# Top-k by repeated MAX8: two short selections taken from below, and 25 instead of 7 rounds of another selection moved into the projection stage

## The chip, the cores and the metric

One core of one Trainium2 chip runs the whole program. The metric is device time in microseconds (us), the median of three runs. The profile is of one execution on the chip, recorded by the hardware profiler. Engines: TensorE (PE in the rows, PEld its weight loads), VectorE (DVE), ScalarE (ACT), GpSimd (POOL) and SyncE (SP, which only issues DMAs).

## The reference, cut to what matters

The program is a two-layer decoder trunk over 1040 tokens (16 meta tokens and 1024 others). Layer 0 mixes by sparse attention beside a gated recurrence, layer 1 by causal pooling; each is followed by a SwiGLU. What the change touches is how the sparse attention chooses its keys:

```
score = einsum('bqhs,bqh->bqs', relu(q_idx . k_idx), w_idx)     # 16 indexer heads
score = where(key_pos <= t, score, -inf)
_, idx = top_k(score, 256)            # equal scores: the lower index wins
valid = idx <= t                      # a row with fewer than 256 causal keys picks masked ones too
# gather k and v at idx, logits with ALiBi, softmax over the valid ones
```

## The kernel before, in words

The queries are cut into nine tiles: tile 0 is the 16 meta tokens, tiles 1 to 8 have 128 queries each. Tile m sees `NKEYS[m]` keys: 16, 144, 272, 400, 528, 656, 784, 912, 1040. Tiles 0 and 1 have no more than 256 keys and need no selection. For the others the kernel doesn't gather: it turns the scores into an additive mask with 0 plus a distance term at the 256 keys chosen and -1e30 elsewhere, and attends over all keys.

A selection of 256 keys is 32 rounds on VectorE. A round is a MAX8 (the eight largest of each row into `top8`) and a match-replace (each of these eight, found in the row, overwritten by `TAKEN`, -3e38); the latter shows in the trace as a short MATCH_VALUE_LOAD and a MATCH_REPLACE8. When all rounds are done, one tensor_scalar makes the mask from what is `TAKEN`.

The program has three stages, with a barrier of all engines between them (`stage()`, line 93).

- **projection** (lines 138 to 702). One list, `order`, built at lines 234 to 270, is walked by every engine, each doing its part of an entry. It brings the input projection, the indexer's scores of tiles 2 to 8 (`sc`), and then, for the rest of the stage, only `slab` entries: slices of the projection weights, split into a high and a low float32r half. TensorE multiplies them, ScalarE empties the banks, and GpSimd makes the low half of each slab (`low`, function `split`), as soon as ScalarE has made the high half; both halves wait until TensorE has read the slab two before. VectorE has no part in the slabs. Behind the walk of `order` each engine has a tail. GpSimd's tail makes two iotas for the mask building (lines 387, 388), a distance row (389, 391), and then for each early tile, once its mask is written (`mask_done`), adds the distance (396) and selects the causal part (344). VectorE's tail is: the 32 rounds of the five early tiles 2 to 6, written as a hardware loop with all five MAX8 ahead of all five replaces and two waits a round for everything before (lines 669 to 681); the five mask writes (685); a wait for the two iotas (`iota_done`); the building of eight small masks for the recurrence (lines 687 to 693, each instruction waiting for the one before); and then the first `ROUNDS_AHEAD` rounds of the late tiles 7 and 8, 7 and 0 of them (lines 700 and 702).
- **mixers** (lines 705 to 1591). 72 steps (m, h), for nine tiles and eight heads, with attention and recurrence woven together. Each step on VectorE adds the mask to the logits of (m, h) with the row maximum (line 1450), writes a score mask of the recurrence (1517 at h = 0, else 1523), copies, adds out-projection quarters (1536), and takes what rounds of the late tiles fall on it (`late_rounds`, lines 1551 and 1563). The rounds of tile 7 not taken ahead are spread evenly over the steps from (1, 0) to (6, 3), those of tile 8 to (7, 3). TensorE's logits of a step (1185) wait for the row maximum of the step before, and the level matmuls of the recurrence (1228) wait for masks written by VectorE and for GpSimd's products (1050, 1054).
- **trunk**: the rest, some 1657 us, in which neither VectorE's selection nor its results appear.

The functions `scores_at`, `projection` and what else the diff touches:

Of the kernel before, what the change touches and what calls it, by code (L numbers as in the profile page):

```python
# [9 lines left out]
ALU = mybir.AluOpType  # L10
ACT = mybir.ActivationFunctionType

P = 128
# [6 lines left out]
HD = 64  # L20
A_WIDTH = A_HEADS * HD
Q_RANK = 256
QC = Q_RANK // P
IDX_HEADS = 16
IDX_WIDTH = IDX_HEADS * HD
TOPK = 256
# [17 lines left out]
NT = len(TILES)  # L44
# [3 lines left out]
NKEYS = [t0 + n for t0, n in TILES]  # L48
SC_OFF = [sum(NKEYS[:m]) for m in range(NT)]
SC_COLS = sum(NKEYS)  # L50
FIRST_TOPK = 2
MASKED = -1.0e30
TAKEN = -3.0e38
TAKEN_BELOW = -2.0e38
# [4 lines left out]
LATE_TILES = (NT - 2, NT - 1)  # L59
LEVELS = 7  # L60
SLOPES = [2.0 ** (-8.0 * (h + 1) / A_HEADS) for h in range(A_HEADS)]
ROUNDS_AHEAD = {NT - 2: 7, NT - 1: 0}


def scores_at(score, m, a, b):

    return score[1][:, a:b] if m == NT - 1 else score[0][:, SC_OFF[m] + a:SC_OFF[m] + b]


def dist_of(dist, m):  # L70

    return dist[:, L - NKEYS[m]:L]
# [65 lines left out]
def projection(nc, c, sem, sb, banks, ident, x, meta, w_in_v, ins, score, cqT, kaT, va, y, qz_dram, vg_dram, kiT, masks, w_qa0):  # L138
# [4 lines left out]
    IC = Q_RANK + HD + IDX_HEADS  # L143
# [30 lines left out]
    wi = sb(c, "wi", [P, NT, IDX_HEADS])  # L174
# [9 lines left out]
    relu = y[:, 0:2, :].rearrange("p m (a f) -> p (m a) f", a=2)  # L184
    qi_raw = y[:, 2, :].rearrange("p (a f t) -> p a f t", a=2, f=4)
    top8 = sb(c, "top8", [P, NT, 8])
    mark = sb(c, "round_mark", [P, 2])
    NS = NR
    stage = relu

# [8 lines left out]
    qi_psum, qi_done = sem("qi_psum"), sem("qi_done")  # L199
    ki_raw, qi_lo = sem("ki_raw"), sem("qi_lo")  # L200
    sc_psum, relu_done, acc_done = sem("sc_psum"), sem("relu_done"), sem("acc_done")
    causal_done, topk_step, mask_done, mask_all = sem("causal_done"), sem("topk_step"), sem("mask_done"), sem("mask_all")
    slab_psum, slab_out, slab_hi, slab_lo = sem("slab_psum"), sem("slab_out"), sem("slab_hi"), sem("slab_lo")
    idx_hi, idx_lo, idx_lo_pool = sem("w_idx_hi"), sem("w_idx_lo"), sem("w_idx_lo_pool")
    dist_done, placed = sem("dist_done"), sem("placed")
# [18 lines left out]
    EARLY = [m for m in TM if m not in LATE_TILES]  # L224
# [38 lines left out]
    for i, (m, _, _, _) in enumerate(units):  # L263
        order.append(("sc", i))
        at = [n for n, u in enumerate(units) if u[0] == m].index(i)
# [60 lines left out]
    @block.gpsimd  # L326
    def _(pool):
        nc.gpsimd.memset(ident[:, :], 0.0).then_inc(ident_zero, 1)
        pool.wait_ge(ident_zero, 1)
        nc.gpsimd.affine_select(out=ident[:, :], in_=ident[:, :], compare_op=ALU.not_equal, fill=1.0, base=0,  # L330
                                pattern=[[-1, P]], channel_multiplier=1).then_inc(ident_done, 1)

        for m in range(FIRST_TOPK):
            at = scores_at(score, m, 0, NKEYS[m])
            nc.gpsimd.iota(at.bitcast(I32), pattern=[[1, NKEYS[m]]], base=1 - NKEYS[m], channel_multiplier=0)\
              .then_inc(dist_done, 1)
            pool.wait_ge(dist_done, 2 * m + 1)
            nc.gpsimd.tensor_copy(at, at.bitcast(I32)).then_inc(dist_done, 1)
        pool.wait_ge(dist_done, 2 * FIRST_TOPK)

        def causal(m, signal):
            n = TILES[m][1]
            at = scores_at(score, m, NKEYS[m] - n, NKEYS[m])[0:n]
            nc.gpsimd.affine_select(out=at, in_=at, compare_op=ALU.is_ge, fill=MASKED, base=0, pattern=[[-1, n]],
                                    channel_multiplier=1).then_inc(signal, 1)

        for m in range(FIRST_TOPK):
            causal(m, mask_all)
        for i in (1, 3):
            at = slice(2 * i, 2 * i + 1)  # L350
            pool.wait_ge(idx_hi, i + 1)
            nc.gpsimd.tensor_tensor(w_idxL[:, at, :], w_idx[:, at, :], w_idxH[:, at, :].bitcast(F32), ALU.subtract)\
              .then_inc(idx_lo_pool, 1)
        pool.wait_ge(idx_lo, 4)
        pool.wait_ge(idx_lo_pool, 2)
        pool.wait_ge(mask_all, FIRST_TOPK)

        def split(j):
            pool.wait_ge(slab_hi, j + 1)
            if j >= 2:  # L360
                pool.wait_ge(slab_psum, last_unit[j - 2] + 1)
            else:
                pool.wait_ge(idx_psum, NT)
            nc.gpsimd.tensor_tensor(slabL[j % 2], slab_raw(j), slabH[j % 2].bitcast(F32), ALU.subtract).then_inc(slab_lo, 1)

        splits = 0
        for what, m, *part in order:
            if what == "qi":
                half = part[0]
                nqi = 2 * nth_q[m] + half  # L370
                pool.wait_ge(qi_done, nqi + 1)
                pool.wait_ge(slab_lo, splits)
                hi = qiT[:, m % 2, 8 * half:8 * half + 8, :].rearrange("p (f two) t -> p two f t", two=2)
                for b in range(2):
                    r, other = slice(HD * b, HD * (b + 1)), slice(HD * (1 - b), HD * (2 - b))
                    nc.gpsimd.tensor_tensor(hi[other, b], qi_raw[r, half], hi[r, b].bitcast(F32), ALU.subtract)\
                      .then_inc(qi_lo, 1)
                    pool.wait_ge(qi_lo, 2 * nqi + b + 1)
            elif what == "causal":
                pool.wait_ge(acc_done, last_of_tile[m] + 1)  # L380
                causal(m, causal_done)
                pool.wait_ge(causal_done, nth_q[m] + 1)
            elif what == "low":
                split(m)
                splits += 1
        pool.wait_ge(qi_psum, 2 * NQ)
        nc.gpsimd.iota(it_s, pattern=[[0, P]], base=0, channel_multiplier=1).then_inc(iota_done, 1)
        nc.gpsimd.iota(it_t, pattern=[[1, P]], base=0, channel_multiplier=0).then_inc(iota_done, 1)
        nc.gpsimd.iota(dist.bitcast(I32), pattern=[[1, L]], base=1 - L, channel_multiplier=0).then_inc(dist_done, 1)
        pool.wait_ge(dist_done, 2 * FIRST_TOPK + 1)  # L390
        nc.gpsimd.tensor_copy(dist, dist.bitcast(I32)).then_inc(dist_done, 1)
        pool.wait_ge(dist_done, 2 * FIRST_TOPK + 2)
        for i, m in enumerate(EARLY):
            pool.wait_ge(mask_done, i + 1)
            at = scores_at(score, m, 0, NKEYS[m])
            nc.gpsimd.tensor_tensor(at, at, dist_of(dist, m), ALU.add).then_inc(placed, 1)
            pool.wait_ge(placed, i + 1)
            causal(m, mask_all)
        pool.wait_ge(mask_all, FIRST_TOPK + len(EARLY))
        pool.wait_ge(causal_done, len(TM))  # L400
# [182 lines left out]
    def _(dve):  # L583
# [11 lines left out]
        for what, m, *part in order:  # L595
            t0, n = TILES[m] if m < NT else (None, None)
            if what == "x":
                dve.wait_ge(hT_act, m + 1)
                for half in range(2):
                    src = banks[:, x_bank(m) + half, :].rearrange("p (k t) -> p k t", k=4)[:, :, 0:n]  # L600
                    at = slice(4 * half, 4 * half + 4)
# [3 lines left out]
                if m == 0:  # L605
                    for i in range(4):
                        at = slice(2 * i + i % 2, 2 * i + 2)
# [3 lines left out]
            if what == "idx":  # L611
                dve.wait_ge(idx_psum, m + 1)
                bank = banks[0:n, 2, :]
                nc.vector.tensor_copy(cqk[0:n, m, 0:Q_RANK + HD], bank[:, 0:Q_RANK + HD])
                nc.vector.bn_stats(bn6[0:n, m, :], bank[:, Q_RANK:Q_RANK + HD])
                nc.vector.tensor_scalar(wi[0:n, m, :], bank[:, Q_RANK + HD:IC], IDX_HEADS ** -0.5 * HD ** -0.5, None,
                                        ALU.mult).then_inc(idx_dve, 1)
            if what == "stats":
                dve.wait_ge(idx_dve, m + 1)
# [13 lines left out]
            if what == "cq":  # L633
# [3 lines left out]
                bank = banks[:, 3, :]  # L637
# [11 lines left out]
            if what == "sc":  # L649
                i = m  # L650
                tile, h, a, kn = units[i]
                dve.wait_ge(relu_done, i + 1)
                at = scores_at(score, tile, a, a + kn)
# [8 lines left out]
                    nc.vector.scalar_tensor_tensor(out=at, in0=relu[:, i % NR, 0:kn], scalar=wi[:, tile, h:h + 1],  # L662
                                                   in1=at, op0=ALU.mult, op1=ALU.add).then_inc(acc_done, 1)

        NM = len(EARLY)
        FREE = 1
        dve.wait_ge(causal_done, NM)
        dve.sem_inc(topk_step, FREE)
        with dve.Fori(0, TOPK // 8) as r:
            for i, m in enumerate(EARLY):  # L670
                at = scores_at(score, m, 0, NKEYS[m])
                if i == 0:
                    dve.wait_ge(topk_step, FREE + r * (2 * NM))
                    nc.vector.memset(mark[:, 0:1], 0.0)
                nc.vector.max(top8[:, m, :], at).then_inc(topk_step, 1)
            for i, m in enumerate(EARLY):
                at = scores_at(score, m, 0, NKEYS[m])
                if i == 0:
                    dve.wait_ge(topk_step, FREE + r * (2 * NM) + NM)
                    nc.vector.memset(mark[:, 1:2], 0.0)  # L680
                nc.vector.match_replace(at, top8[:, m, :], at, TAKEN).then_inc(topk_step, 1)
        dve.wait_ge(topk_step, FREE + TOPK // 8 * 2 * NM)
        for m in EARLY:
            at = scores_at(score, m, 0, NKEYS[m])
            nc.vector.tensor_scalar(at, at, TAKEN_BELOW, MASKED, ALU.is_ge, ALU.mult).then_inc(mask_done, 1)
        dve.wait_ge(iota_done, 2)
        linked(nc.vector.tensor_tensor(xor, it_s, it_t, ALU.bitwise_xor))
        linked(nc.vector.tensor_tensor(after, it_t, it_s, ALU.is_gt))
# [5 lines left out]
        for m in LATE_TILES:  # L694
            at = scores_at(score, m, 0, NKEYS[m])
            dve.wait_ge(causal_done, nth_q[m] + 1)
            for r in range(ROUNDS_AHEAD[m]):
                if r:
# [6 lines left out]
def mixers(nc, c, sem, sb, banks, ident, x, meta, ins, score, masks, w_qa0, cqT, kaT, va, y, qz_dram, vg_dram, raw, draw):  # L705
# [125 lines left out]

    ROUNDS = {t: TOPK // 8 - ROUNDS_AHEAD[t] for t in LATE_TILES}
    LATE0 = A_HEADS
# [1552 lines left out]
```

## Time and profile before

| | us |
|---|---|
| median of three runs | 2566.35 (2563.48 to 2567.36) |
| span of the profiled execution, the only time stated for it | 2563.6 |
| TensorE busy in it | 2475.8 (97%) |
| VectorE busy | 1293.5 (50%) |
| ScalarE busy | 849.8 (33%) |
| GpSimd busy | 1064.7 (42%) |

The profile lists, for each stretch of the span, how long each engine was busy, and for each instruction or group of instructions start, duration, line of the kernel, output and inputs; in square brackets stands how long the engine sat idle before it and what ended that. Start times are microseconds from the first instruction. The projection stage reaches to about 467, the mixers to about 906, the trunk to the end. Matmul ends are modelled by the profiler, and a few records can be missing.

### The profile page before, as it was taken

How to read it: one execution, taken by the hardware profiler on the slowest of the kernel's cores; microseconds unless marked ns; L12 is line 12 of the kernel's file. 1: busy time of each engine (PE TensorE's matmuls, PEld its weight loads, DVE VectorE, ACT ScalarE, POOL GpSimd, SP SyncE). 2: the span in 40 equal slices, each digit the busy share in tenths (PEclk: the TensorE clock that was granted, in tenths of full speed). 3: DMA queues.
4: the chain of work that ended last, by engine and by line, in shares of the span. 5: the costliest groups of instructions: out<-in, count | busy, mean ns of one | idle time of the engine just before them, and what ended most of it. 6: DMA issues, size and time to landing. Idle time of an engine off the chain costs nothing.

```text
span 2563.6 us, 36221 instructions
## 1 busy us (share of the span) xinstructions
PE 2475.8 (97%) x14044; PEld 2133.9 (83%) x14044; DVE 1293.5 (50%) x2493; ACT 849.8 (33%) x1417; POOL 1064.7 (42%) x622
## 2 busy tenths in 40 slices
PE   7999999889999989999999999999999999999997
PEld 7889999768888779899998888888888888888885
DVE  6789999798886423333333332323323332232224
ACT  3685222333443223322223423322333232332222
POOL 1433113364554414444443534444444453455342
PEclk9999999899999999999999999999999999999998
DMA  4101230333333233333233323333333233334331
GB/s 138 34 18 44 91 102 24 107 109 110 101 102 104 83 103 111 112 89 87 89 99 91 90 66 108 90 107 88 86 99 91 74 115 99 94 87 116 112 95 48
DMA packets 274997, 231.39 MB, mean 90 GB/s; under 512 B 10768, under 2 KB 255568, under 8 KB 274832
## 3 DMA queue, kind: packets, MB, share of 16 engines
q1 hardware_dynamic: 266640, 220.59, 29.0%
q10 hardware_dynamic: 8192, 8.52, 0.9%
q8 instruction: 113, 1.85, 0.3%
q14 instruction: 52, 0.43, 0.1%
HBM read 215.81 MB, written 12.71 MB: 89 GB/s over the span
## 4 chain that ended last, share of the span: by engine, by line
PE 59%; ACT 1%; DMA 1%; POOL 1%; DVE 1%; issue 0%; POOLq 0%; SPq 0%; ACTq 0%; DVEq 0%
PE banks L2019 37%; PE banks L2053 19%; PE banks L2089 1%; PE banks L2067 1%; PE banks L2076 1%; PE banks L1716 0%; DMA last_draw<-in_w_down 0%; PE banks L2044 0%; PE banks L2047 0%; POOL dL L1937 0%; DMA cq_raw<-in_w_up 0%; POOL wL L1930 0%; ACT dH L2139 0%; DVE y L2270 0%; ACT hH L1726 0%
## 5 line engine op out<-in xcount | busy, mean ns | idle before, releaser
L1930 POOL TENSOR_TENSOR wL<-cq_raw,wH 128x2048 fp32r<-128x2048 f32 x87 | 405.9, 4665 | 532.3 <-ACT wH L2133 532.3
L2019 PE MATMUL banks<-hL,wH 128*128 128x512 f32 (+1 forms) x1760 | 619.2, 352 | 6.5 <-ACT hid L2148 3.8
L2019 PE MATMUL banks<-hH,wL 128*128 128x512 f32 (+1 forms) x1760 | 618.3, 351 | 0.0
L2019 PE MATMUL banks<-hH,wH 128*128 128x512 f32 (+1 forms) x1760 | 616.5, 350 | 0.0
L2244 DVE TENSOR_TENSOR hid<-hid,banks 128x512 f32<-128x512 f32 (+1 forms) x110 | 64.4, 585 | 728.4 <-PE banks L2019 624.3
L2019 PEld LDWEIGHTS banks<-hL,wH 128*128 128x128 f32 x1760 | 331.6, 188 | 55.4 <-ACT hid L2148 4.6
L2019 PEld LDWEIGHTS banks<-hH,wL 128*128 128x128 f32 x1760 | 331.6, 188 | 46.4
L2019 PEld LDWEIGHTS banks<-hH,wH 128*128 128x128 f32 x1760 | 332.2, 189 | 44.9
L1937 POOL TENSOR_TENSOR dL<-last_draw,dH 128x1024 fp32r<-128x1024 f32 x88 | 220.8, 2509 | 322.2 <-ACT dH L2139 322.1
L2270 DVE TENSOR_TENSOR y<-y,banks 128x512 f32<-128x512 f32 (+1 forms) x340 | 232.3, 686 | 195.4 <-PE banks L2053 194.4
L2053 PE MATMUL banks<-dH,hidL 128*128 128x512 f32 x704 | 279.2, 397 | 2.3 <-issue 2.3
L2053 PE MATMUL banks<-dL,hidH 128*128 128x512 f32 x704 | 277.9, 395 | 0.0
L2053 PE MATMUL banks<-dH,hidH 128*128 128x512 f32 x704 | 277.5, 394 | 0.0
L2139 ACT ACTIVATE dH<-last_draw 128x1024 fp32r<-128x1024 f32 x88 | 93.4, 1061 | 517.1 <-PE banks L2053 341.3
L2150 ACT ACTIVATE hidH<-hid 128x512 fp32r<-128x512 f32 (+1 forms) x110 | 60.4, 549 | 382.4 <-DVE hid L2244 382.4
L2133 ACT ACTIVATE wH<-cq_raw 128x2048 fp32r<-128x2048 f32 x87 | 166.0, 1908 | 39.9 <-DMA cq_raw<-in_w_up 37.6
L2053 PEld LDWEIGHTS banks<-dH,hidL 128*128 128x128 f32 x704 | 132.3, 188 | 34.9 <-issue 2.7
L1050 POOL TENSOR_TENSOR qp<-qp,tot 64x256 f32<-64x256 f32 x112 | 79.5, 710 | 194.3 <-PE banks L1228 189.9
L2053 PEld LDWEIGHTS banks<-dH,hidH 128*128 128x128 f32 x704 | 132.7, 188 | 31.4
L2053 PEld LDWEIGHTS banks<-dL,hidH 128*128 128x128 f32 x704 | 132.7, 188 | 30.6
L482 PE MATMUL banks<-shared,hH 128*128 128x256 f32 (+1 forms) x648 | 136.9, 280 | 0.0
L1311 ACT ACTIVATE probs<-probs,nmax 16x16 f32<-16x16 f32 (+8 forms) x72 | 52.9, 735 | 207.1 <-DVE nmax L1463 206.9
(268 smaller groups left out, 4273.4 us busy)
## 6 DMA issues: line engine op xcount, KB each, us to landing
cq_raw<-in_w_gate SPq DMA_DIRECT2D x88, 512.0 KB, 4.5
cq_raw<-in_w_up SPq DMA_DIRECT2D x88, 512.0 KB, 6.0
last_draw<-in_w_down SPq DMA_DIRECT2D x88, 512.0 KB, 3.4
w_out_part<-in_w_out SPq DMA_DIRECT2D x60, 512.0 KB, 4.1
va<-in_w_in SPq DMA_DIRECT2D x10, 1024.0 KB, 5.4
va<-in_x SPq DMA_DIRECT2D x8, 512.0 KB, 4.4
vg_scratch<-y ACTq DMA_DIRECT2D x32, 128.0 KB, 1.7
y<-in_x SPq DMA_DIRECT2D x8, 512.0 KB, 7.9
```

Of the source, the lines that this page charges most:

```text
L482: last = nc.tensor.matmul(banks[0:n, bank, 0:SW], h[:, k, a:a + n], w[:, k, :], start=first, stop=stop)
L1050: nc.gpsimd.tensor_tensor(late, late, blocks[r, :, 0, :].to_broadcast([HD, n, 2 ** l]), ALU.mult)\
L1311: nc.scalar.activation(at, at, ACT.Exp, bias=nmax[0:n, i % 2, 2:3], scale=SLOPES[h], accum_out=sums[0:n, m % 2, h:h + 1])\
L1930: nc.gpsimd.tensor_tensor(wL[:, ff % 2, :, :, :].rearrange("p g k f -> p (g k f)"), raw[:, :, :, :].rearrange("p g k f -> p (g k f)"), wH[ ...
L1937: nc.gpsimd.tensor_tensor(dL[:, ff % 2, :], draw, dH[:, ff % 2, :].bitcast(F32), ALU.subtract)\
L2019: last = nc.tensor.matmul(banks[:, GU + (2 * q + g) % 3, 0:n], wt[:, ff % 2, g, k, :], h[:, k, a:a + n], start=(k == 0 and part == 0), sto ...
L2053: last = nc.tensor.matmul(banks[0:n, DN + num % 3, :], h[:, (2 * g + u) % 3, t0 - ph.t0:t0 - ph.t0 + n], wt[:, u, (j % 2) * 512:(j % 2 + 1 ...
L2133: nc.scalar.activation(wH[:, ff % 2, :, :, :], raw[:, :, :, :], ACT.Copy).then_inc(w_hi, 2)
L2139: nc.scalar.activation(dH[:, ff % 2, :], draw, ACT.Copy).then_inc(d_hi, 1)
L2150: nc.scalar.activation(hidH[:, ff % 3, a - ph.t0:a - ph.t0 + n], hid[:, q % 2, 0:n], ACT.Copy)\
L2244: nc.vector.tensor_tensor(hid[:, q % 2, 0:n], hid[:, q % 2, 0:n], banks[:, GU + (2 * q + 1) % 3, 0:n], ALU.mult)\
L2270: nc.vector.tensor_tensor(at, at, banks[0:n, DN + num % 3, :], ALU.add).then_inc(y_added, 1)
```

## The change

It has three parts. Tiles 2 and 3 have 272 and 400 keys, 16 and 144 more than are chosen; their scores are now made negative (the indexer weights times -1, the causal fill +1e30), and the rounds take away the 16 and 144 keys that are *not* chosen, 2 and 18 rounds. The replace reads and writes the row backwards, so that of equal scores the later key goes first, and the mask write compares with `is_lt` instead of `is_ge`. The hardware loop becomes 32 rounds written out, in each of which only the tiles that still have rounds take part, and each instruction waits on a semaphore of its own tile; the two memsets of a round that carried the old waits go. Last, `ROUNDS_AHEAD` of tile 7 is 25 instead of 7, so that 18 rounds more stand at the end of VectorE's tail and 18 fewer in the mixers. Nothing else is moved.

```diff
-ROUNDS_AHEAD = {NT - 2: 7, NT - 1: 0}
+ROUNDS_AHEAD = {NT - 2: 25, NT - 1: 0}
+FROM_BELOW = (2, 3)
+EARLY_ROUNDS = {m: (NKEYS[m] - TOPK if m in FROM_BELOW else TOPK) // 8 for m in range(FIRST_TOPK, NT - 2)}
...
-        def causal(m, signal):
+        def causal(m, signal, fill=MASKED):
...
-                causal(m, causal_done)
+                causal(m, causal_done, -MASKED if m in FROM_BELOW else MASKED)
...
-                nc.vector.tensor_scalar(wi[0:n, m, :], bank[:, Q_RANK + HD:IC], IDX_HEADS ** -0.5 * HD ** -0.5, None,
+                scale = IDX_HEADS ** -0.5 * HD ** -0.5
+                nc.vector.tensor_scalar(wi[0:n, m, :], bank[:, Q_RANK + HD:IC], -scale if m in FROM_BELOW else scale, None,
...
-        NM = len(EARLY)
-        FREE = 1
-        dve.wait_ge(causal_done, NM)
-        dve.sem_inc(topk_step, FREE)
-        with dve.Fori(0, TOPK // 8) as r:
-            for i, m in enumerate(EARLY):
+        def backwards(ap):
+
+            return ap[:, ::-1]
+
+        dve.wait_ge(causal_done, len(EARLY))
+        for r in range(TOPK // 8):
+            live = [m for m in EARLY if r < EARLY_ROUNDS[m]]
+            for m in live:
+                if r:
+                    dve.wait_ge(early_taken[m], 2 * r)
+                nc.vector.max(top8[:, m, :], scores_at(score, m, 0, NKEYS[m])).then_inc(early_taken[m], 1)
+            for m in live:
                 at = scores_at(score, m, 0, NKEYS[m])
-                if i == 0:
-                    dve.wait_ge(topk_step, FREE + r * (2 * NM))
-                    nc.vector.memset(mark[:, 0:1], 0.0)
-                nc.vector.max(top8[:, m, :], at).then_inc(topk_step, 1)
-            for i, m in enumerate(EARLY):
-                at = scores_at(score, m, 0, NKEYS[m])
-                if i == 0:
-                    dve.wait_ge(topk_step, FREE + r * (2 * NM) + NM)
-                    nc.vector.memset(mark[:, 1:2], 0.0)
-                nc.vector.match_replace(at, top8[:, m, :], at, TAKEN).then_inc(topk_step, 1)
-        dve.wait_ge(topk_step, FREE + TOPK // 8 * 2 * NM)
+                if m in FROM_BELOW:
+                    at = backwards(at)
+                dve.wait_ge(early_taken[m], 2 * r + 1)
+                nc.vector.match_replace(at, top8[:, m, :], at, TAKEN).then_inc(early_taken[m], 1)
         for m in EARLY:
             at = scores_at(score, m, 0, NKEYS[m])
-            nc.vector.tensor_scalar(at, at, TAKEN_BELOW, MASKED, ALU.is_ge, ALU.mult).then_inc(mask_done, 1)
+            dve.wait_ge(early_taken[m], 2 * EARLY_ROUNDS[m])
+            nc.vector.tensor_scalar(at, at, TAKEN_BELOW, MASKED, ALU.is_lt if m in FROM_BELOW else ALU.is_ge, ALU.mult)\
+              .then_inc(mask_done, 1)
         dve.wait_ge(iota_done, 2)
```

## Rows read from the trace of the kernel before

**Rows 1.** Windows: stretch, length, busy us of PE, PEld, DVE, ACT, POOL; PEclk, DMA.
```profile
437.70:467.10 29.40, 28.95 (x246) 28.27 (x245) 28.00 (x43) 5.81 (x19) 8.37 (x10) 1.00 0.00 1
...
491.10:784.00 292.90, 272.77 (x1800) 228.73 (x1802) 258.35 (x477) 110.65 (x301) 162.12 (x219) 0.98 0.36 108
```

**Rows 2.** Timeline of ScalarE, end of the projection stage: start, us, engine, line, operation.
```profile
466.69 0.38 ACT L507 ACTIVATE va<-banks 128x256 f32<-128x256 f32 x1 [2.46 <-PE banks L482]
468.11 1.28 ACT L1303 ACT_TABLE_LOAD   x1 [1.04 <-PEq L98]
```

**Rows 3.** Timeline of VectorE: mask building and the first late rounds.
```profile
440.98 0.37 DVE L687 TENSOR_TENSOR y<-y 128x128 int32<-128x128 int32 x1
...
445.10 1.89 DVE L691 SCALAR_TENSOR_TENSOR kiT<-y 128x128 uint8<-128x128 int32 x1
...
447.72 0.23 DVE L690 TENSOR_SCALAR y<-y 128x128 int32<-128x128 int32 x1
...
448.31 0.23 DVE L690 TENSOR_SCALAR y<-y 128x128 int32<-128x128 int32 x1
...
450.33 1.11 DVE L700 MAX8 top<-y 128x8 f32<-128x912 f32 x1
...
452.68 1.11 DVE L700 MAX8 top<-y 128x8 f32<-128x912 f32 x1
```

**Rows 4.** Timeline of VectorE: one round of the early loop.
```profile
223.08 0.44 DVE L675 MAX8 top<-y 128x8 f32<-128x272 f32 x1
...
223.44 2.79 DVE L675 MAX8 top<-y 128x8 f32<-128x400 f32 x4
226.27 0.09 DVE L681 MATCH_VALUE_LOAD y<-top,y 128x8 f32 x1
...
226.69 0.08 DVE L681 MATCH_VALUE_LOAD y<-top,y 128x8 f32 x1
...
229.79 0.44 DVE L675 MAX8 top<-y 128x8 f32<-128x272 f32 x1
```

**Rows 5.** VectorE by group, 491 to 784: count, busy us, mean ns, idle before.
```profile
L1563 DVE MATCH_REPLACE8 y<-late_top,y 128x912 f32<-128x912 f32 x25 | 27.5, 1102 | 0.0
L1551 DVE MAX8 late_top<-y 128x8 f32<-128x912 f32 x25 | 27.5, 1101 | 0.0
```

**Rows 6.** Timeline of GpSimd: last split, iotas, adds of the early tiles.
```profile
418.68 4.63 POOL L364 TENSOR_TENSOR slab1L<-slab_last,shared 128x2048 fp32r<-128x2048 f32 x1 [20.81 <-ACT shared L495]
...
423.45 0.24 POOL L388 IOTA y<- 128x128 int32 x1
...
424.70 1.05 POOL L391 CAST y<-y 128x1040 f32<-128x1040 int32 x1
438.17 0.78 POOL L396 TENSOR_TENSOR y<-y 128x272 f32<-128x272 f32 x1 [12.41 <-DVE y L685]
...
444.95 1.89 POOL L396 TENSOR_TENSOR y<-y 128x784 f32<-128x784 f32 x1
```

**Rows 7.** Waits of TensorE, 491 to 784: in total us, times, longest.
```profile
PE banks L1228 <- DVE S L1517: 7.6, 6, 2.5
...
PE banks L1228 <- POOL key L1054: 3.7, 3, 1.6
...
PE banks L1185 <- DVE nmax L1450: 3.2, 3, 1.9
...
PE banks L1228 <- DVE S L1523: 1.6, 2, 1.0
...
PE banks L1156 <- DVE y L1536: 1.3, 1, 1.3
PE banks L1124 <- DVE y L1536: 1.3, 1, 1.3
```

**Rows 8.** Busy time of the stretch of tile 5 (columns as in rows 1).
```profile
674.00:727.40 53.40, 52.64 (x364) 45.80 (x366) 47.86 (x88) 21.29 (x51) 28.04 (x36) 1.00 0.35 101
```

**Rows 9.** Busy time and granted clock right behind the barrier (columns as in rows 1).
```profile
470.00:472.00 2.00, 2.00 (x5) 0.97 (x5) 1.57 (x4) 1.51 (x7) 0.99 (x2) 0.50 0.81 293
```

More of the change, by code:

```diff
@@ L61 @@
 SLOPES = [2.0 ** (-8.0 * (h + 1) / A_HEADS) for h in range(A_HEADS)]
-ROUNDS_AHEAD = {NT - 2: 7, NT - 1: 0}
+ROUNDS_AHEAD = {NT - 2: 25, NT - 1: 0}
+FROM_BELOW = (2, 3)
+EARLY_ROUNDS = {m: (NKEYS[m] - TOPK if m in FROM_BELOW else TOPK) // 8 for m in range(FIRST_TOPK, NT - 2)}
+assert all((NKEYS[m] - TOPK) % 8 == 0 for m in FROM_BELOW)
 def scores_at(score, m, a, b):
@@ L186, in projection @@
     top8 = sb(c, "top8", [P, NT, 8])
-    mark = sb(c, "round_mark", [P, 2])
     NS = NR
@@ L201, in projection @@
     sc_psum, relu_done, acc_done = sem("sc_psum"), sem("relu_done"), sem("acc_done")
-    causal_done, topk_step, mask_done, mask_all = sem("causal_done"), sem("topk_step"), sem("mask_done"), sem("mask_all")
+    causal_done, mask_done, mask_all = sem("causal_done"), sem("mask_done"), sem("mask_all")
+    early_taken = {m: sem(f"early_taken{m}") for m in EARLY_ROUNDS}
     slab_psum, slab_out, slab_hi, slab_lo = sem("slab_psum"), sem("slab_out"), sem("slab_hi"), sem("slab_lo")
@@ L339, in _ @@
         pool.wait_ge(dist_done, 2 * FIRST_TOPK)
-        def causal(m, signal):
+        def causal(m, signal, fill=MASKED):
             n = TILES[m][1]
             at = scores_at(score, m, NKEYS[m] - n, NKEYS[m])[0:n]
-            nc.gpsimd.affine_select(out=at, in_=at, compare_op=ALU.is_ge, fill=MASKED, base=0, pattern=[[-1, n]],
+            nc.gpsimd.affine_select(out=at, in_=at, compare_op=ALU.is_ge, fill=fill, base=0, pattern=[[-1, n]],
                                     channel_multiplier=1).then_inc(signal, 1)
```

## The prediction

> **What bounds the kernel now.** I read the busy times by stretch first, then VectorE's own timeline at the end of the projection stage, then GpSimd's and ScalarE's there, then TensorE's waits in the mixer stage. The reader is to see two different limits. In the last 29.4 us of the projection stage TensorE is busy 28.95 us and VectorE 28.00 us [rows 1]: both run to the barrier. ScalarE empties TensorE's last bank at 466.69 and is done at 467.07; VectorE's seven rounds run from 450.33 at 2.35 us each to about 466.8; the next stage starts at 468.11 [rows 2, 3]. So the stage ends with TensorE, and VectorE is 0.3 us from being the one that ends it. In the mixer stage (491.1 to 784) VectorE is busy 258.35 us of 292.9 and TensorE 272.77 us [rows 1]: both are loaded, and which one waits has to be read step by step. After 784 nothing of the change is left; I take that time over unchanged.
>
> **The change part by part.** All sums start from the profiled execution, whose only stated time is its span, 2563.6 us; the median of the runs is 2.75 us above it, and I carry that difference along.
>
> *The early loop.* A round now starts with the shortest tile's MAX8 at 223.08; the replaces start at 226.27, the next round at 229.79: 6.71 us a round [rows 4]. A round of the 272-key tile costs 223.44 - 223.08 = 0.36 us for MAX8 and 226.69 - 226.27 = 0.42 us for the replace. The 912-key tile's instructions take 1.10 us [rows 5] and the 272-key tile's MAX8 0.44, 1.03 ns a key, so I put the 400-key tile's at 0.13 us more, 0.49 and 0.55. Removed: 30 x 0.78 + 14 x 1.04 = 38.0 us. The two waits of each round for everything before them also go, since each instruction now waits only for its own tile; they are worth between 0 and 0.25 us a round (2.35 us for a round where each instruction waits for the last, against 55.0 / 25 = 2.20 us in the mixer stage, where two tiles alternate [rows 3, 5]), so 0 to 8 us. The loop, the five mask writes behind it and all else in front of 440.98 [rows 3] end 38 to 46 us earlier: at about 395 to 403 instead of 441.
>
> *What stands behind that.* The next VectorE instruction is the xor at line 687, behind a wait for GpSimd's two iotas. GpSimd issues them after the last split of its written order: the split runs at 418.68 for 4.63 us, and the second iota ends at 423.45 + 0.24 = 423.69 [rows 6]. The split itself sat idle 20.81 us for ScalarE's half of it [rows 6], which by the code waits until TensorE has read the slab two before, and TensorE does not change here. Now the wait costs nothing (VectorE comes 17 us later). In the changed kernel VectorE stands there from about 400 to 423.7, and behind that wait are queued, in order, the mask building and all 25 rounds. So what the early loop gives back is not usable for the rounds added, except for the 441.0 - 423.7 = 17.3 us by which the mask building moves forward. The same 20 to 28 us hide every uncertainty of the early loop: a replace on a reversed row at double time would cost 2 x 0.42 + 18 x 0.55 = 10.7 us, and unrolled code that loses some us is covered as well. Past 423.7 each microsecond would cost one.
>
> *The mask building*, line 687 to the first round, takes 450.33 - 440.98 = 9.35 us. Undisturbed, a pair of instructions takes 448.31 - 447.72 = 0.59 us, and the whole (seven pairs, three single ones) about 5.2 us; the rest is GpSimd: the 1.89 us instruction at 445.10 ends with GpSimd's 1.89 us add at 444.95 [rows 3, 6]. Before, three of the five adds fell on it. Now GpSimd begins them right behind its cast (424.70 + 1.05), because their masks are long there, and all five, 444.95 + 1.89 - 438.17 = 8.7 us with the selects between them, fall on it. Bounds: 5.2 us (no disturbance) and 12.6 us (nothing but one pair per add until 434.8, then two pairs). I take 11.0, the measured 9.35 and 1.6 us for the two short adds. The Trainium skill ("SBUF — State Buffer", "Who interferes with whom") says that VectorE and GpSimd share a port pair as a lock, and that an instruction with two SBUF inputs is held only by a GpSimd instruction that reads SBUF, the loser for the whole instruction. By that rule the third iota would hold nothing, the cast one pair and each add one pair, which makes 12.0 us and the sum 1.0 us more; the trace agrees in that the 1.89 us lie side by side.
>
> *The rounds*: 25 x 2.35 = 58.75 us, with GpSimd idle for nearly all of them as for the seven now [rows 3]. VectorE ends at 423.7 + 11.0 + 58.75 = 493.45 (487.7 to 495.1), against 467.07 for ScalarE now. The barrier and the start of the next stage stay as they are. **Projection stage: +26.4 us (20.6 to 28.0).**
>
> *The mixer stage* loses 18 of the 25 rounds of the 912-key tile: 18 x 2.20 = 39.6 us of VectorE [rows 5]. The end can gain between 0 and all of it. What TensorE waits for there bounds it better: gaps of 7.6 us for the first score mask of a layer step (L1517), 3.2 us for the row maxima, 1.6, 1.3 and 1.3 us for other VectorE results, 15.0 us together [rows 7]. Of the 7.6 us only the MAX8 of the 912-key tile that stands ahead of L1517 goes, 1.1 us in each of five tiles (in the first one it stays), 5.5 us. Of the other 7.4 us a part lives on: in the first tile the chain TensorE, GpSimd, TensorE (3.7 us of gaps ended by GpSimd's key product [rows 7]) is tight by itself. From the fifth 128-query tile on TensorE has no room: 52.64 us busy of 53.4 [rows 8]. I take 10 us, the 5.5 and some three fifths of the 7.4. Six of the seven rounds that stay move to other steps, where out-projection matmuls cover them; nothing is added for that.
>
> *TensorE's clock.* It idles some 26 us longer at the barrier. The granted clock is 0.50 from 470 to 472, though TensorE idled only about 1.5 us before [rows 9]; the matmuls kept there for it bring it back. I add 1 us for a start at 1.2 GHz throughout; 0 at the least, and at the most 12 us, about the TensorE work of the 24 us long first part of the stage at half speed.
>
> Sum: +26.4 - 10 + 1 = +17.4; span 2581.0, and with 2.75 on top 2583.8, **2584 us**.
>
> **The rivals.**
> - *The whole VectorE time comes off the path (faster).* VectorE idles only 34.6 of the 292.9 us of the mixer stage [rows 1], so taking 39.6 us from it could shorten the stage by as much: 26.4 - 39.6 = -13.2, 2553 us. It decides from 26.4 us of gain on, two thirds of the time removed. Against it: TensorE's idle time in that stage is 20.1 us in all.
> - *The wait for the iotas does not bite (faster).* If GpSimd got to its iotas by 400, VectorE would be done at about 400 + 11 + 59 = 470 and the stage nearly as now; with the 10 us gained, 2556 to 2560. For it: nothing but the order in GpSimd's program; against: the split at 418.68 [rows 6] stands ahead of them there.
> - *TensorE and GpSimd bound the mixer stage by themselves*, and the 15.0 us of gaps only change their name: no gain, 2594.
> - *The clock stays at its lower level* well into the first tiles: 8 to 12 us more, 2591 to 2595.
> - *The early loop is not shortened as told* (reversed rows or the unrolled code eat more than the 20 us of cover): up to 441.0 + 9.35 + 58.75 = 509.1, 42.0 us late, 2599.
>
> **How the numbers follow.** Forecast 0.74, full gain 0.06, no wait 0.04, no gain in the mixers 0.09, clock 0.04, loop not shortened 0.03. A measurement of this kernel tells 0.2% (5 us) from no change. The first rival and most of the second are faster by more than that: 0.09; within 0.2% needs the mixers to give some 21 to 32 us or the wait to cost less than half: 0.03; slower 0.88. The forecast's own range is 2573 (+20.6 - 15 + 1) to 2592 (+28.0 - 4 + 1, rounded up); the range reaches to 2596 to take in no gain and the clock.
>
> **What would show it.** Right: VectorE idle before line 687 from about 400 to 423.7, ended by GpSimd's iota; 25 rounds of about 2.35 us there; TensorE idle some 26 us before the barrier; TensorE's gaps behind L1517 and the row maxima smaller, and the stage from the first tile to 784 shorter by 5 to 15 us. Wrong: no idle time ahead of line 687; a replace of 272 or 400 keys slower than 0.43 and 0.56 us; a mixer stage shorter by over 20 us; a granted clock of 0.5 for long after the barrier.

## The result, and the profile after

The changed kernel takes 2587.39 us, the median of four runs (2585.97 to 2588.16), against 2566.86 us before (2563.48 to 2570.33, four runs): a ratio of 1.0079 [1.0065, 1.0094], 20.5 us slower. The forecast was 2584, slower. The profiled execution has a span of 2584.0 us, 20.4 us above that of before.

VectorE's timeline after the change; the columns are start, duration, engine, line, operation, and in brackets the idle time before it with what ended it:

```profile
220.97 3.14 DVE L679 MAX8 top<-y 128x8 f32<-128x272 f32 x5
...
224.10 0.43 DVE L685 MATCH_REPLACE8 y<-top,y 128x272 f32<-128x272 f32 x1
...
224.51 0.56 DVE L685 MATCH_REPLACE8 y<-top,y 128x400 f32<-128x400 f32 x1
...
390.01 1.83 DVE L689 TENSOR_SCALAR y<-y 128x272 f32<-128x272 f32 x5
421.59 0.29 DVE L692 TENSOR_TENSOR y<-y 128x128 int32<-128x128 int32 x1 [29.75 <-POOL y L391]
...
422.62 1.15 DVE L696 SCALAR_TENSOR_TENSOR kiT<-y 128x128 uint8<-128x128 int32 x1
...
430.36 1.89 DVE L696 SCALAR_TENSOR_TENSOR kiT<-y 128x128 uint8<-128x128 int32 x1
...
433.25 1.11 DVE L705 MAX8 top<-y 128x8 f32<-128x912 f32 x1
...
435.60 1.11 DVE L705 MAX8 top<-y 128x8 f32<-128x912 f32 x1
...
490.90 1.09 DVE L707 MATCH_REPLACE8 y<-top,y 128x912 f32<-128x912 f32 x1
```

The line to see is the one at 421.59, the xor of the mask building, which stood at 440.98 in [rows 3]. VectorE ends the rounds of the early selections at 390.0, 169.0 us after it began them at 220.97, where before it needed 214.7 (32 rounds of 6.71 us [rows 4]), and their five mask writes at 391.8. Then it sits idle for 29.75 us, and what ends that is GpSimd's second iota. GpSimd's timeline shows why the iota is not there sooner:

```profile
416.58 4.60 POOL L367 TENSOR_TENSOR slab1L<-slab_last,shared 128x2048 fp32r<-128x2048 f32 x1 [20.27 <-ACT shared L498]
...
421.32 0.24 POOL L391 IOTA y<- 128x128 int32 x1
421.51 1.00 POOL L392 IOTA y<- 128x1040 int32 x1
422.57 1.05 POOL L394 CAST y<-y 128x1040 f32<-128x1040 int32 x1
...
430.22 1.89 POOL L399 TENSOR_TENSOR y<-y 128x784 f32<-128x784 f32 x1
```

The split ahead of it waited 20.27 us for ScalarE, as in [rows 6]; GpSimd had nothing to do in that time and could not go on to the iotas. (In this execution the selections begin 2.1 us earlier than in the one of before, and so does what follows. Four other kernels below with the same order up to there begin them at 221.33 to 223.00, so I don't count it as the change's.) VectorE then builds the masks in 433.25 - 421.59 = 11.66 us and does 25 rounds of 2.35 us, to 491.99. ScalarE, which ended the stage in [rows 2], has by then been done for 27 us (PEq in the brackets is TensorE's instruction sequencer, here at the barrier):

```profile
464.58 0.38 ACT L510 ACTIVATE va<-banks 128x256 f32<-128x256 f32 x1 [2.46 <-PE banks L485]
493.08 1.28 ACT L1308 ACT_TABLE_LOAD   x1 [28.11 <-PEq L101]
```

The idle time ahead of the next stage's table load was 1.04 us in [rows 2] and is 28.11 us here: the stage is 27.1 us longer for the same iota. Busy times by stretch (length, then PE, PEld, DVE, ACT and POOL busy; TensorE's granted clock as a share of its full speed; DMA share; GB/s):

```profile
464.00:493.00 29.00, 0.55 (x5) 0.34 (x3) 27.20 (x36) 0.38 (x1) 0.00 (x0) 0.58 0.00 0
...
517.00:802.00 285.00, 269.10 (x1815) 226.48 (x1814) 224.68 (x424) 110.84 (x302) 164.22 (x221) 0.99 0.36 112
...
872.00:880.00 8.00, 8.00 (x33) 7.08 (x34) 0.69 (x1) 1.30 (x3) 0.00 (x0) 0.50 0.00 0
```

In the first stretch VectorE works alone, 27.20 of 29 us; in [rows 1] TensorE and VectorE ran to the barrier together. In the mixers VectorE now has slack (224.68 of 285 us; 258.35 of 292.9 in [rows 1]), and TensorE's waits, in total us, times and longest, have changed over:

```profile
PE banks L1233 <- POOL key L1059: 9.0, 7, 1.8
PE banks L1233 <- DVE S L1522: 2.5, 3, 1.0
PE banks L1161 <- DVE y L1541: 1.6, 1, 1.6
PE banks L1190 <- DVE nmax L1455: 1.1, 2, 0.9
```

Against [rows 7] the gaps that VectorE ends have gone from 15.0 to 5.2 us, while those that GpSimd ends have grown from 3.7 to 9.0: part of each gap has only changed its name. The gaps listed here and in [rows 7] come to 18.7 us before and 14.2 after.

The 20.4 us of span come together as follows, each from the starts of the same instruction in both traces: start of the next stage +25.0 (468.10 to 493.07, the 27.1 less the 2.1); from there to the first row maximum 9.0 instead of 7.5 us, +1.4 unrounded; tile 0 -0.3; tiles 1 to 7 -8.9 (353.3 to 344.3); tile 8, to its last row maximum, +5.0 (61.3 to 66.3); the rest of the program -1.8. The +5.0 sit in one step where the granted clock is 0.50, its lower level of 1.2 GHz, from 872 to 880, with TensorE busy throughout. In the 6 us ahead of it TensorE was busy 5.49 us at 0.97.

### The profile page after: what moved, and what is told of

It is laid out like the page before. It is cut to its first block, busy times and chain, and to the rows that moved or that the text cites. A ratio compares the mean times of both kernels' runs of the same rounds, so it can differ in the third digit from the quotient of the medians.

```text
span 2584.0 us, 35895 instructions
## 1 busy us (share of the span) xinstructions
PE 2474.0 (96%) x14044; PEld 2133.3 (83%) x14044; DVE 1258.4 (49%) x2297; ACT 849.8 (33%) x1417; POOL 1067.5 (41%) x622
## 4 chain that ended last, share of the span: by engine, by line
PE 59%; DMA 1%; POOL 1%; ACT 1%; DVE 1%; issue 0%; POOLq 0%; SPq 0%; ACTq 0%; DVEq 0%
PE banks L2024 36%; PE banks L2058 19%; PE banks L2094 1%; PE banks L2072 1%; DMA last_draw<-in_w_down 1%; PE banks L1721 1%; PE banks L2081 1%; POOL dL L1942 0%; PE banks L2049 0%; PE banks L2052 0%; DMA cq_raw<-in_w_up 0%; ACT dH L2144 0%; POOL wL L1935 0%; DVE y L2275 0%; ACT hH L1731 0%
## 5 line engine op out<-in xcount | busy, mean ns | idle before, releaser
L485 PE MATMUL banks<-shared,hL 128*128 128x256 f32 (+1 forms) x432 | 120.7, 280 | 0.0
```

What stands on the lines that cost most here:

```text
L485: last = nc.tensor.matmul(banks[0:n, bank, 0:SW], h[:, k, a:a + n], w[:, k, :], start=first, stop=stop)
```

## The experiments

Theory: VectorE's tail is a queue with a fixed wait in it, so what the early loop saves in front of the wait is lost, and what is added behind it is paid in full. The rivals: the early loop did not become shorter, the mixers gave nothing or far more, the idle TensorE costs its clock.

**The added rounds put ahead of the wait.** All of the change stays; only the 25 rounds change places with the mask building.

```diff
-        dve.wait_ge(iota_done, 2)
-        linked(nc.vector.tensor_tensor(xor, it_s, it_t, ALU.bitwise_xor))
...
         for m in LATE_TILES:
...
+        dve.wait_ge(iota_done, 2)
+        linked(nc.vector.tensor_tensor(xor, it_s, it_t, ALU.bitwise_xor))
...
```

> The changed kernel with only VectorE's order altered: the 25 rounds of the 912-key tile stand ahead of the wait for the iotas and of the mask building, not behind them. Theory (the added rounds are late because they queue behind the wait for GpSimd's iotas): VectorE is free at about 392, the rounds take 58.75 us (to about 451), the mask building 5 to 6 us with GpSimd idle (to about 457), so the stage ends with TensorE at about 465 as before; the mixer stage keeps its 8 to 10 us: 2557 to 2561 us, 26 to 30 below the changed kernel and 6 to 10 below the kernel before. Rival (18 rounds, 42 us, are more than the early loop gives back, wherever they stand): 2580 to 2588.

Measured: 2557.61 us (2554.26 to 2559.86) against 2568.51 for before on that chip, ratio 0.9963 [0.9948, 0.9977]. VectorE's timeline of this kernel:

```profile
390.40 1.79 DVE L689 TENSOR_SCALAR y<-y 128x272 f32<-128x272 f32 x5
392.12 1.09 DVE L697 MAX8 top<-y 128x8 f32<-128x912 f32 x1
...
450.76 0.28 DVE L701 TENSOR_TENSOR y<-y 128x128 int32<-128x128 int32 x1
...
455.52 0.23 DVE L707 TENSOR_SCALAR kiT<-y 128x128 uint8<-128x128 int32 x1
466.56 0.48 DVE L1439 MEMSET key<- 128x512 f32 x1 [10.82 <-PEq L101]
```

and ScalarE's:

```profile
464.94 0.38 ACT L510 ACTIVATE va<-banks 128x256 f32<-128x256 f32 x1 [2.46 <-PE banks L485]
466.39 1.28 ACT L1308 ACT_TABLE_LOAD   x1 [1.06 <-PEq L101]
```

The rounds follow the early mask writes without a gap, the masks come when the iotas are long done, and VectorE is finished 10.8 us before the stage ends, which again it does with ScalarE (1.06 us, as in [rows 2]). The same work in another order is some 30 us faster than the changed kernel and 10.9 faster than before: all of the loss hung on the place behind the wait.

**The iotas early.** Here the order of the changed kernel stays, and GpSimd issues the two iotas right behind the causal select of the last tile.

```diff
                 pool.wait_ge(causal_done, nth_q[m] + 1)
+                if m == NT - 1:
+                    pool.wait_ge(qi_psum, 2 * NQ)
+                    nc.gpsimd.iota(it_s, pattern=[[0, P]], base=0, channel_multiplier=1).then_inc(iota_done, 1)
+                    nc.gpsimd.iota(it_t, pattern=[[1, P]], base=0, channel_multiplier=0).then_inc(iota_done, 1)
...
-        pool.wait_ge(qi_psum, 2 * NQ)
-        nc.gpsimd.iota(it_s, pattern=[[0, P]], base=0, channel_multiplier=1).then_inc(iota_done, 1)
-        nc.gpsimd.iota(it_t, pattern=[[1, P]], base=0, channel_multiplier=0).then_inc(iota_done, 1)
```

> The changed kernel with GpSimd's two iotas issued right after its part of the last score tile (about 224) instead of after all slab halves; VectorE's order is that of the changed kernel, the wait is still written but should be over. Theory: VectorE has no idle time at about 392; mask building 5 to 10 us (GpSimd's slab half of 5 us falls on it), 25 rounds by 456 to 461, the stage ends with TensorE: 2556 to 2561, as with the rounds put ahead of the masks. Rival (GpSimd's split and adds slow VectorE so far that it ends later than TensorE anyway): over 2565.

Measured: 2557.93 us (2553.55 to 2561.17) against 2568.20, ratio 0.9955 [0.9938, 0.9972]. VectorE's timeline:

```profile
391.49 1.79 DVE L690 TENSOR_SCALAR y<-y 128x272 f32<-128x272 f32 x5
393.21 0.27 DVE L693 TENSOR_TENSOR y<-y 128x128 int32<-128x128 int32 x1
393.52 4.59 DVE L694 TENSOR_TENSOR y<-y 128x128 int32<-128x128 int32 x1
```

The second iota ran at 223.27, the wait is gone, and so is the loss. The two kernels take the wait away from either end and agree within 0.4 us in their medians and to 0.1% in their ratios: it is the wait and nothing else about the 25 rounds. (The 4.59 us are one compare that stood beside a split of GpSimd; it is hidden here.)

**Each part alone.** First the selections from below with 7 rounds ahead:

```diff
-ROUNDS_AHEAD = {NT - 2: 25, NT - 1: 0}
+ROUNDS_AHEAD = {NT - 2: 7, NT - 1: 0}
```

> The changed kernel with 7 instead of 25 rounds ahead: selection from below and the loop written out, alone. Theory: VectorE stands before the iotas until about 422, then 11.7 us of mask building and 7 x 2.35 us, done at about 450, 15 us before TensorE; TensorE ends the stage as before and the mixers are unchanged: 2564 to 2569, no difference. Rival (VectorE's saved 45 us in the early loop are worth something by themselves): 2555 or less. Rival (replaces on a reversed row are slow): the early loop ends later than 395, still no difference in time.

Measured: 2571.76 us (2561.84 to 2576.64, ten runs), ratio 1.0015 [1.0001, 1.0029], VectorE's wait at the same place:

```profile
422.04 0.29 DVE L692 TENSOR_TENSOR y<-y 128x128 int32<-128x128 int32 x1 [29.77 <-POOL y L391]
```

The 45 us taken off VectorE buy nothing: they turn into 29.77 us of idle time and an earlier end of VectorE. The median lies 3 us above the kernel before instead of beside it, and its interval just excludes 1. In the one execution that was profiled the stage ends as before, with ScalarE (its next table load has 1.07 us of idle time ahead of it); tile 3 of the mixers is 6.3 us longer than before, at a granted clock of 0.78 and 0.71 in 575 to 585 and 585 to 595. Whether this makes the 3 us of the median is not shown.

Then the 25 rounds with all selections from above:

```diff
-FROM_BELOW = (2, 3)
+FROM_BELOW = ()
```

> The changed kernel with no tile taken from below: all five early tiles have 32 rounds (written out), 25 rounds ahead. Theory: without drains between the rounds one takes about 6.5 instead of 6.71 us, VectorE comes to the iotas at about 431, later than they are there, builds the masks in 9.4 to 11.7 us and has done 25 rounds at 500 to 503: 2594 to 2598 us, only 6 to 10 above the changed kernel, so that taking two tiles from below, 38 us of VectorE, gave only that. Rival (the early loop's savings count in full): 38 us above the changed kernel, 2625. If the written-out loop is no faster than the hardware loop: 2601 to 2604.

Measured: 2592.81 us (2588.51 to 2595.43), just under the 2594 expected at least, ratio 1.0095 [1.0071, 1.0119]. VectorE's timeline:

```profile
222.68 3.14 DVE L679 MAX8 top<-y 128x8 f32<-128x272 f32 x5
...
428.62 1.82 DVE L689 TENSOR_SCALAR y<-y 128x272 f32<-128x272 f32 x5
430.33 0.31 DVE L692 TENSOR_TENSOR y<-y 128x128 int32<-128x128 int32 x1
...
441.07 1.11 DVE L705 MAX8 top<-y 128x8 f32<-128x912 f32 x1
```

Without the selections from below VectorE reaches the xor at 430.33, and no idle time stands there: the wait is already over. ScalarE's idle time ahead of the next stage is 34.21 us, against 28.11 with both parts. So taking two tiles from below, 36.9 us of VectorE's time (205.9 us for the loop here, 169.0 there), was worth 6.1 us. This kernel also separates two gains of the loop: the written-out rounds, with waits of their own and without the two memsets, take 206 us instead of 214.7. The 8.7 us are these three things together (written out, own waits, no memsets); no run parts them.

**The mixers alone.** The kernel before, with 18 rounds of tile 7 left out of the mixers and done nowhere:

```diff
-    ROUNDS = {t: TOPK // 8 - ROUNDS_AHEAD[t] for t in LATE_TILES}
+    ROUNDS = {NT - 2: 7, NT - 1: 32}
```

> The kernel before, with the 18 rounds taken out of the mixer stage and put nowhere (18 of the 32 rounds of the 912-key tile are left out, so its selection is incomplete). Measures what the mixer stage alone gains. Theory (TensorE and the chain with GpSimd bound that stage; VectorE ends only 15 us of TensorE's gaps): 8 to 10 us, 2557 to 2559. Rival (all VectorE time there is on the path): 36 to 40 us, 2527 to 2531. Rival (nothing of it is): 2565 to 2569.

Measured: 2556.55 us (2550.75 to 2559.87), ratio 0.9953 [0.9937, 0.9969]: 12 us less by the medians, 8 to 16 by the interval. TensorE's waits in 491 to 784:

```profile
PE banks L1228 <- POOL key L1054: 7.1, 6, 1.6
PE banks L1228 <- DVE S L1517: 2.5, 3, 1.0
PE banks L1156 <- DVE y L1536: 1.6, 1, 1.6
PE banks L1185 <- DVE nmax L1450: 1.1, 2, 0.9
```

The 39.6 us of rounds left out (VectorE's busy time in tiles 1 to 7 falls by 34 us, from 258.35 to 224.2) give about 12, three tenths of them. VectorE's gaps fall as in the changed kernel, and GpSimd's key product takes over as the thing that is late. Neither the full gain (2527) nor none is left. In the profiled executions the difference is 9.2 us: 6.8 in tiles 0 to 7, and 2.4 in the trunk, where the two programs are the same.

**Thirteen rounds ahead.** The changed kernel with 13 instead of 25, chosen so that VectorE ends with ScalarE:

```diff
-ROUNDS_AHEAD = {NT - 2: 25, NT - 1: 0}
+ROUNDS_AHEAD = {NT - 2: 13, NT - 1: 0}
```

> The changed kernel with 13 instead of 25 rounds ahead. Theory (a fixed wait, then a queue): VectorE leaves the iotas at about 421.6, has the masks at 433.3 and 13 rounds at 463.8, about 1 us before TensorE's last bank is out at 465: the stage is not lengthened and the mixer stage gains 1 to 4 us for 6 of 18 rounds: 2563 to 2567, 0 to 4 below the kernel before. Rival (each round moved costs the same, in proportion between 7 and 25 rounds): 6 of 18 of 20.5 us, 2574 to 2576.

Measured: 2559.76 us (2556.23 to 2572.02), ratio 0.9964 [0.9951, 0.9977]: 8.4 us below before, where I had expected 0 to 4. The stage ends with ScalarE at 466.99 and the next table load has 1.07 us ahead of it, so the loss is gone, as expected. The gain of the mixers is not in proportion to the rounds: 6 rounds removed give 8.4 us, 18 removed give 10.3 (the iotas early, same chip), and the intervals overlap. Tiles 4 to 7, which no drop of the clock touches, take 222.2 us before, 218.6 here and 218.1 with the iotas early, and TensorE's gaps ended by VectorE and by GpSimd's key product together 18.7, 13.5 and 12.1 us in tiles 1 to 7. The step of my expectation that failed is the scaling by rounds; that it matters in which steps a round stands ahead of a result that TensorE waits for fits these numbers, but no run tests it by itself. The highest of the seven runs, 2572.02, is the profiled one, and its trace shows why:

```profile
566.00:576.00 10.00, 8.42 (x54) 6.52 (x53) 9.93 (x21) 3.82 (x14) 6.56 (x13) 0.97 0.45 131
...
576.00:586.00 10.00, 10.00 (x47) 9.81 (x47) 5.76 (x10) 1.91 (x5) 2.52 (x3) 0.50 0.01 2
```

After 10 us in which TensorE was busy 8.42 us, the granted clock is 0.50 for the next 10, and tile 3 takes 55.5 us instead of 45.9. Tile 8 has such a drop too (66.3 us).

**TensorE kept busy.** The changed kernel, with two unused 128x512 matmuls per round on TensorE from round 13 on.

```diff
+        pe.wait_ge(slab_out, len(slab_units))
+        for r in range(13, ROUNDS_AHEAD[NT - 2]):
+            pe.wait_ge(late_taken, 2 * r)
+            for _ in range(2):
+                nc.tensor.matmul(banks[:, 0, :], ident[:, :], va[:, 1, :], start=True, stop=True)
```

> The changed kernel with TensorE kept working through the wait at the barrier: two idle-data matmuls (512 columns, result unused) per round of VectorE, from the 13th round on. Measures what TensorE's idle time costs by its clock. Theory (1 to 2 us at the start of the mixer stage and nothing lasting): m = 0 starts its first step about 7.5 instead of 9.0 us after the barrier, 2585 to 2588 in all. Rival (the lower clock after the long idle time costs the 5 to 10 us by which the stage is worse than the sum): 2577 to 2582.

Measured: 2584.92 us (2582.12 to 2586.54), ratio 1.0064 [1.0048, 1.008]. Its windows:

```profile
464.00:494.00 30.00, 24.98 (x62) 9.62 (x60) 28.25 (x37) 0.38 (x1) 0.00 (x0) 1.00 0.00 1
494.00:502.00 8.00, 7.81 (x44) 5.19 (x45) 4.78 (x9) 2.83 (x8) 5.42 (x11) 0.79 0.41 115
```

The granted clock is 1.00 up to the barrier instead of 0.58, and the way from the barrier to the first row maximum is 7.5 us again instead of 9.0. That would price the idle TensorE at about 1.5 us of the 20, but three kernels in which TensorE works up to the barrier need 9.1 us for the same way: the one with 7 rounds ahead, the one with the early iotas and the one below. The windows of the early iotas:

```profile
437.00:467.00 30.00, 29.00 (x247) 28.32 (x245) 23.58 (x31) 5.81 (x19) 0.00 (x0) 1.00 0.00 1
469.50:475.50 6.00, 6.00 (x12) 2.43 (x12) 3.00 (x4) 1.50 (x7) 3.40 (x9) 0.50 0.46 147
```

In every kernel the granted clock is 0.50 for a while behind the barrier, in the one before from about 470 to 473, and with the early iotas for twice as long, though the stage ahead ran at 1.00 in both. So it is not shown that the idle time makes the 1.5 us. The length of every mixer tile is that of the changed kernel, tile 8's 66.3 us too: that drop does not need the idle time.

**A version of both cures with more rounds.** The iotas early, the mask building ahead of all selections, tile 7's rounds woven into the early loop from its seventh round on, and 29 ahead instead of 25.

```diff
+JOINS = 6
+            if r >= JOINS:
+                live.append((T7, r - JOINS, late_taken))
```

> A version meant to beat both: iotas early, mask building ahead of the selections (about 221 to 231), and the 912-key tile's rounds woven into the written-out loop from its seventh round on, where they take about 2.10 instead of 2.35 us; 29 rounds of that tile ahead (26 woven, 3 behind the early mask writes), 3 left for the mixer stage. Theory: VectorE done at 459 to 463, GpSimd's adds at about 463, TensorE ends the stage; mixers gain 7 to 11 us: 2555 to 2560, at or up to 2 us below the rounds-before-masks kernel. If the weaving drains the pipeline (2.35 a round): VectorE ends at 466 to 470, 2558 to 2564.

Measured: 2558.36 us (2555.19 to 2560.11), ratio 0.9959 [0.9946, 0.9971]. GpSimd's timeline:

```profile
457.60 2.00 POOL L401 TENSOR_TENSOR y<-y 128x272 f32<-128x272 f32 x1 [31.93 <-DVE y L702]
...
465.23 1.88 POOL L401 TENSOR_TENSOR y<-y 128x784 f32<-128x784 f32 x1
```

It is no better than the simple reordering. VectorE is done at 465.88, where 459 to 463 was expected: the selections now end so late that GpSimd's five adds finish at 467.1, beside ScalarE's last bank, and four rounds fewer in the mixers give nothing that these runs can tell. Four versions (this one, the reordering, the early iotas, 13 rounds) lie 8 to 11 us, 0.4%, below the kernel before; 25 rounds ahead of the mask building is the simplest of those with no round left behind the wait.

## Why the prediction was right, and where its terms were off

- **The wait that swallows the saving: shown.** VectorE idle in front of the xor, ended by the iota (29.75 us), in the changed kernel and with the first part alone; both ways of removing the wait remove the loss. The rival in which the wait does not bite was priced at 2556 to 2560, and the kernel in which it was made not to bite measured 2557.93.
- **The early loop: 38 to 46 us predicted, 45.7 measured** (214.7 - 169.0), of which 8.7 came from the writing out with its own waits and without the memsets, where the forecast had 0 to 8 for the waits, and 36.9 from the rounds, where it had 38.0. The five mask writes took 1.83 us instead of 3.35, when GpSimd's adds ran beside them. With them VectorE came to the wait 47 us earlier (440.98 to 391.84, less the 2.1), just past the forecast's 46; the wait swallowed that too. A reversed replace takes 0.43 and 0.56 us, what the forecast had for a forward one.
- **The mask building: 11.0 predicted, 11.66 measured.** The term was 0.7 short: GpSimd's cast held a pair too (1.15 us at 422.62, where 0.29 is undisturbed). Without GpSimd the whole takes 455.75 - 450.76 = 4.99 us (the rounds ahead of the masks), against the lower bound of 5.2. By the rule of the Trainium skill ("SBUF — State Buffer", "Who interferes with whom") it was to be 12.0; the trace agrees in this too, that the iota that only writes held nothing (0.29 us at 421.59 beside it), and the 1.89 us instruction again lies beside a 1.89 us add. As the forecast used the rule, it counted only instructions with two inputs; one with a single input was lengthened too: the shift at 423.80 took 0.76 us instead of 0.23, beside the 0.77 us add at 423.71.
- **The rounds: 58.75 predicted, 58.74 measured.** The stage: +26.4 predicted, +27.1 at the same iota.
- **The mixers: -10 predicted, close in part by luck.** Tiles 0 to 7 gave 9.2 us in the profile; the rounds left out alone gave 12 [8, 16] by the medians and 6.5 for tiles 1 to 7 in the profile. The 2.4 us between that and the 8.9 of the changed kernel lie in tile 1, which took 34.6 us at a granted clock of 0.96 there, 37.0 at 0.82 with the rounds left out and 37.5 at 0.83 before: they go with the clock, which the term did not hold. The mechanism of the rest was as told: the gaps ahead of the first score masks fall from 7.6 to 2.5 us, all those that VectorE ends from 15.0 to 5.2. That GpSimd's gaps would grow by 5.3 us was only allowed for as "a part lives on", so that all the gaps listed fall by 4.5 us and not by 10.
- **The clock: +1 predicted for the start, +1.4 measured, its cause not shown.** The granted clock was 0.50 for some 6 us behind the barrier, as forecast, and 0.98 in tile 0, so the rival of a lasting low clock is out. But three kernels without the long idle time before the barrier have the same 9.1 us, so the term may have been met by luck. Not foreseen were the 5.0 us in tile 8, a drop of the granted clock in the middle of the stage. The span's difference of 20.4 exceeds the forecast's 17.4 by 3.0: 5.0 for this, 0.7 for the masks, 0.8 for tiles 0 to 7, 0.4 for the clock at the start, less the 2.1 by which this execution was early and the 1.8 in the rest. Such drops hit tile 3 in two other kernels and tile 8 with 13 rounds ahead. Within a kernel the slower runs list the lower mean granted clock (13 rounds: 2572.02 us at 0.985, 2556.23 at 0.992); that such drops make this spread is not shown, as one execution of each kernel was profiled, and what starts them is left open. Keeping TensorE busy in the stage before does not remove the one in tile 8.

## What to carry to other kernels

Work that is moved to the end of an engine's queue also stands behind every wait that queue already holds: look up what ends each of those waits before counting the time freed in front of it. If the wait is for something cheap from an engine that happens to be late (here 0.24 us of iota behind a 4.6 us split that waits itself), issue that early, or put the added work ahead of the wait; either was worth 30 us here. Time taken from an engine that then waits, or off steps where another engine is next to be late, is worth a fraction of itself: 36.9 us gave 6, and 39.6 us gave about 12.

## What the runs showed of the hardware

- A MATCH_REPLACE8 whose row is read and written with a negative step took 0.43 us at 272 and 0.56 us at 400 keys, the same as the forward one of the same size in the kernel with all selections from above.
- A round of the five early tiles took 6.44 us where each instruction waits for its own tile's last one (205.94 us for 32), and 6.71 us as a hardware loop with two waits a round for everything before and two memsets [rows 4].
- Behind the barrier the granted clock was 0.50 for some 3 us in the kernel before and some 6 us with the iotas early, though TensorE worked up to the barrier at 1.00 in both.
- One compare with two inputs in SBUF took 4.59 us instead of 0.29 beside a split of GpSimd, which itself took 5.34 us there instead of 4.63: the early iotas trade the wait for this, at a place where it is hidden.
